# Prompt-layer work placed inside two long latent attentions; one layer-1 attention takes its keys in two passes

**Profiler page.** One profiled execution on the slowest core, in us unless ns is written; L12 is line 12 of the kernel. 1 busy time (PEld: TensorE's weight loads), 2 busy tenths in 40 slices (PEclk: granted clock), 3 DMA queues, 4 the chain that ended last, 5 costly groups with the idle time before them and its releaser, 6 DMA issues.

```text
span 1139.4 us, 21127 instructions; the slowest of 8 cores (1127.2 to 1139.4 us)
## 1 busy us (share of the span) xinstructions
PE 868.2 (76%) x7894; PEld 442.2 (39%) x7996; DVE 521.0 (46%) x955; ACT 622.5 (55%) x800; POOL 353.2 (31%) x405
## 2 busy tenths in 40 slices
PE   2466875777989898998888765598667797888765
PEld 0155433334434444444433343353343343344332
DVE  0047765373365345634632134447646634553113
ACT  0156323015778777777874676723222266777981
POOL 2134430242432244034322122355026134404004
PEclk9988998689999999999988977889878888999897
DMA  8899301840400000000035759324000002000001
GB/s 210 270 260 185 103 1 28 107 70 18 123 1 2 1 11 1 2 1 11 1 65 177 222 53 205 59 36 94 1 1 1 1 2 102 1 2 38 38 1 74
DMA packets 41061, 73.51 MB, mean 65 GB/s; under 512 B 8896, under 2 KB 17344, under 8 KB 40960
## 3 DMA queue, kind: packets, MB, share of 16 engines
q1 hardware_dynamic: 27360, 52.07, 15.0%
q0 software_dynamic: 13600, 20.09, 12.2%
HBM read 78.85 MB, written 9.45 MB: 78 GB/s over the span
## 4 chain that ended last, share of the span: by engine, by line
PE 50%; DVE 14%; ACT 12%; issue 10%; DMA 8%; POOL 4%; SPq 2%; DVEq 1%; ACTq 0%; POOLq 0%
PE pp L613 10%; PE pp L650 9%; PE pp L749 7%; PE pp L718 7%; ACT pt L950 6%; PE pp L565 5%; DMA wo<-w_ada 3%; PE pp L586 3%; DVE R L1002 2%; ACT xn L829 2%; PE pp L481 2%; SPq L1596 2%; PE pp L501 2%; PE pp L524 1%; PE pp L542 1%
## 5 line engine op out<-in xcount | busy, mean ns | idle before, releaser
L950 ACT ACTIVATE pt<-pp 128x1024 bf16<-128x1024 f32 x448 | 435.4, 1022 | 163.0 <-PE pp L718 144.6
L613 PE MATMUL pp<-xn,wi 128*128 128x512 bf16 x730 | 180.9, 391 | 11.5 <-DVE R L1159 7.1
L1471 POOL TENSOR_TENSOR xb<-R,xb 128x512 f32<-128x512 f32 x56 | 71.0, 1270 | 195.8 <-DVE R L1226 193.5
L749 PEld LDWEIGHTS pp<-V,pt 128*128 128x128 bf16 x2368 | 84.6, 100 | 64.6 <-issue 61.3
L613 PEld LDWEIGHTS pp<-xn,wi 128*128 128x128 bf16 x768 | 71.9, 100 | 88.8 <-issue 10.1
L749 PE MATMUL pp<-V,pt 128*128 128x65 bf16 x2368 | 103.2, 198 | 1.7 <-ACT pt L950 1.7
L1226 DVE TENSOR_TENSOR R<-pp,gbc 128x512 f32<-128x512 f32 x64 | 44.0, 690 | 112.4 <-PE pp L650 112.4
L718 PE MATMUL pp<-qg,KT 64*128 64x512 bf16 x576 | 92.5, 398 | 0.2
L565 PE MATMUL pp<-wi,xn 128*128 128x512 bf16 x237 | 67.4, 420 | 11.4 <-DVE qg L1124 7.7
L501 PE MATMUL pp<-identb,R 128*128 128x128 bf16 x480 | 44.2, 264 | 41.5 <-DVE R L1002 25.4
L1398 POOL TENSOR_TENSOR rs<-ss,half 128x8 f32<-128x8 f32 x42 | 73.0, 1737 | 8.9 <-POOL ss L1391 8.7
(11 more groups left out here) (165 smaller groups left out, 1202.7 us busy)
## 6 DMA issues: line engine op xcount, KB each, us to landing
wo<-w_ada SPq DMA_DIRECT2D x48, 256.0 KB, 7.0
xb<-xs SPq DMA_DIRECT2D x4, 2048.0 KB, 18.8
wi<-w_in POOLq DMA_DIRECT2D x2, 3072.0 KB, 52.7
qg<-w_ada SPq DMA_DIRECT2D x24, 256.0 KB, 4.4
R<-w_ada SPq DMA_DIRECT2D x24, 256.0 KB, 6.2
wi<-w_in POOLq DMA_DIRECT2D x4, 1024.0 KB, 27.2
ys<-xb SPq DMA_DIRECT2D x8, 512.0 KB, 2.6
mixf<-rows POOLq DMA_DIRECT2D x13, 256.0 KB, 8.5
```

What stands on the lines that cost most here:

```text
L613: mm = first(e.matmul(banks[b], lhsT=wi[:, k, FEATS[name]:FEATS[name] + 128], rhs=xn[:, k, :], start=(k == 0), stop=(k == 7)))
L749: mm = e.matmul(banks[4 + ab][:, 66 * i:66 * i + 65], lhsT=pt[:, idx % NPT, ab * 512 + i * 128:ab * 512 + (i + 1) * 128], rhs=V[:, vt, ab, ...
L950: e.activation(out=pt[:, idx % NPT, :], in_=pp[:, st * 512:(st + 2) * 512], func=AF.Exp, scale=0.125)._wait_ge(*at("st", a, idx)).then_inc ...
L1471: e.tensor_tensor(out=x, in0=R3[:, m % 2, :], in1=x, op=ALU.add)._wait_ge(*at("dve_om", t, i, nn)).then_inc(*up("pool_acc", t, i, nn))
```

**Timings so far.**

| what | value |
|---|---|
| time, median of 3 | 1150.73 us (1149.43 to 1153.65) |
| profiled execution, span of its slowest core | 1139.4 us |
| span of the other cores | 1127.2 to 1139.1 us |
| TensorE matmul busy | 868.2 us, 76% |
| ScalarE busy | 622.5 us, 55% |
| VectorE busy | 521.0 us, 46% |
| GpSimd busy | 353.2 us, 31% |
| mean granted TensorE clock | 0.905 |
| chain that ended last | PE 50%, DVE 14%, ACT 12%, issue 10%, DMA 8%, POOL 4% |

**Task.**

```python
def _layer(x, mod, ...):
    shift, scl, gate = jnp.split(mod, 3, axis=-1)
    xn = _rmsnorm(x, norm_g) * (1 + scl) + shift
    proj = xn @ w_in                      # 1024 -> 2816
    q, k, v, z_a, h_c, b_c, c_c, z_c, u_p, z_p = jnp.split(proj, SPLIT_IDX, axis=-1)
    ...                                   # q, k: head RMSNorm; latent ones: rotary, cached context keys and values behind
    attn = _attend(q, k_all, v_all) * jax.nn.silu(z_a)
    conv = b_c * _short_conv(c_c * h_c, conv_w, conv_b) * jax.nn.silu(z_c)
    pool = _pool_mix(u_p, pool_w, pool_scale) * jax.nn.silu(z_p)
    out = jnp.concatenate([attn, conv, pool], axis=-1) @ w_out
    return x + gate * out, k, v

for l in range(DEPTH):                    # prompt: mod from silu(c_ctx) @ w_ada[l] + b_ada[l]
    h, k_l, v_l = _layer(h, ..., None, None, None)
for l in range(DEPTH):                    # latent: mod from silu(c) @ w_ada[l] + b_ada[l]
    z, _, _ = _layer(z, ..., angs, cache_k[:, l], cache_v[:, l])
```

**Patch.**

- `P0` and `P1` lose their stages. Their projections and output projections become filler in the attentions of `S0[1]` and `S1[1]`, and their 8 attention items stand between the second and third head pair of those attentions (`SEGMENTS`).
- The stage ahead of the first latent attention keeps the keys and only 11 of the 20 projection tiles of `S0[0]`. The other nine, the two late modulation pieces of layer 0 and all six of layer 1 go into the attention of `S0[0]` (`woven`, `MODS`).
- The first projections of `S1[0]` go into the attention of `S0[3]`. The attention of `S1[0]` runs its first two head pairs over 14 key tiles, and over the last four key tiles at its end; the partial sums are kept in `part` and added. The fourth key group of layer 1 is made inside that attention, and its row statistics are taken tile by tile.
- Query and gate buffers become three instead of two, the prompt has its own key buffer and rows in `xb`, and the modulation weights pass through `wo` in both layers. The load of the `Z` and feature weights (`WF`) is issued behind the key phase; before, it was issued with that of the `Q` weights.
- The order of the two layer-1 query groups is turned round, and `COST` is changed.

```diff
-S1 = [("S", 1, g) for g in (1, 0)]
-STEPS = [P0] + S0 + [P1] + S1
-PARITY = {t: i % 2 for i, t in enumerate(STEPS)}
-ROPE_ORDER = K0 + S0 + K1 + S1
+S1 = [("S", 1, g) for g in (0, 1)]
+LATENT = S0 + S1
+PARITY = {t: i % 2 for i, t in enumerate(LATENT)}
+PARITY[P0] = PARITY[P1] = 2
...
-COST = {"MA": 5, "MT": 5, "N": 2, "KV": 8, "KT": 1, "Q": 8, "QT": 1, "Z": 8, "H": 3, "f": 8, "PO": 1, "O": 8, "CK": 1, "AT": 1}
+COST = {"MA": 9, "MT": 8, "N": 3, "KV": 8, "KT": 1, "Q": 8, "QT": 1, "Z": 8, "H": 5, "f": 8, "PO": 1, "O": 8, "CK": 1, "AT": 1}
...
+def buffers_from(t):
+
+    if t[0] == "P":
+        return [P0] if t == P1 else []
+    i = LATENT.index(t)
+    return [LATENT[i - 2]] if i >= 2 else []
...
+def woven(main, groups):
+
+    u, at = [], 0
+    for i, x in enumerate(main):
+        u.append(x)
+        while at < len(groups) and (at + 1) * len(main) <= (i + 1) * len(groups):
+            u += groups[at]
+            at += 1
+    return u + [x for g in groups[at:] for x in g]
+
+
+def in_groups(mods):
+
+    g = []
+    for u in mods:
+        if u[0] == "MA" and u[3] == 0:
+            g.append([])
+        g[-1].append(u)
+    return g
+
+
...
+ALL_KEYS = tuple(range(18))
+FIRST_KEYS = (12, 13, 14, 15, 8, 9, 10, 11, 0, 1, 2, 3, 16, 17)
+LAST_KEYS = (4, 5, 6, 7)
+SHORT = [(P0, j, (0, 1)) for j in range(4)], [(P1, j, (0, 1)) for j in range(4)]
+LONG = {t: [(t, j, ALL_KEYS) for j in range(4)] for t in LATENT}
+SEGMENTS = dict(LONG)
+SEGMENTS[S0[1]] = LONG[S0[1]][0:2] + SHORT[0] + LONG[S0[1]][2:4]
+SEGMENTS[S1[0]] = [(S1[0], 0, FIRST_KEYS), (S1[0], 1, FIRST_KEYS), (S1[0], 2, FIRST_KEYS + LAST_KEYS), (S1[0], 3, ALL_KEYS),
+                   (S1[0], 0, LAST_KEYS), (S1[0], 1, LAST_KEYS)]
+SEGMENTS[S1[1]] = LONG[S1[1]][0:2] + SHORT[1] + LONG[S1[1]][2:4]
+
...
+def turned_at(a):
+
+    out, n = {}, len(attention_items(a))
+    for end, s in segment_ends(a).items():
+        if ends_head(a, s) and end < n:
+            short = s + 1 < len(SEGMENTS[a]) and len(SEGMENTS[a][s + 1][2]) == 2
+            out[end + (1 if short else 3)] = SEGMENTS[a][s][0:2]
+    return out
+
...
+MODS = in_groups(mod_units(0, (4, 5))) + in_groups(mod_units(1, range(6)))
+QB, QD = query_units(S0[1]), query_units(S0[2])
...
 PROGRAM = [
-    (None, [("S", K0[0]), ("W3", 0), ("S", K0[1])] + mod_units(0, (0, 1, 2, 3)) + norm_units(K0[0])
-     + key_phase(K0, P0, (K0[2], K0[3], P0), True) + [("RL", S0[0]), ("KX", P0), ("KV", P0, 0), ("KV", P0, 1), ("KT", K0[3]),
-                                                      ("KC", P0), ("CK", 0)] + proj_units(P0, [("KT", P0)])),
-    (P0, halo_units(S0[0]) + norm_units(S0[0]) + proj_units(S0[0])[0:2]),
-    (None, mod_units(0, (4, 5)) + [("AT", P0, 3)] + proj_units(S0[0])[2:]),
-    (S0[0], [("Y", S0[1])] + halo_units(S0[1]) + norm_units(S0[1])[1:] + out_units(P0) + [("by", 20), ("RL", S0[1])] + proj_units(S0[1])),
-    (S0[1], [("Y", S0[2])] + halo_units(S0[2]) + [("AT", S0[0], 3)] + norm_units(S0[2])[1:] + out_units(S0[0]) + [("by", 20), ("RL", S0[2])]
-     + proj_units(S0[2])),
-    (S0[2], [("Y", S0[3])] + halo_units(S0[3]) + [("AT", S0[1], 3)] + norm_units(S0[3])[1:] + out_units(S0[1]) + [("by", 20), ("RL", S0[3])]
-     + proj_units(S0[3])),
-    (S0[3], [("W1",), ("S", K1[0]), ("AT", S0[2], 3)] + mixed_units(out_units(S0[2]), mod_units(1, range(6))) + [("by", 20), ("RL", K1[0]), ("RL", K1[1]), ("RL", K1[2])]
-     + mod_units(1, range(6))[5:] + [("by", 46)]
-     + norm_units(K1[0]) + [("W3", 1), ("S", K1[1]), ("CK", 1)] + key_phase(K1[0:3], None, (K1[2],)) + [("S", P1)]),
-    (None, [("Y", P1), ("AT", S0[3], 3), ("N", P1, 0), ("N", P1, 1)] + out_units(S0[3]) + [("N", P1, 2), ("N", P1, 3)]
-     + [("W2",), ("KT", K1[2]), ("RL", K1[3]), ("RL", S1[0]), ("KX", P1), ("KV", P1, 0), ("KV", P1, 1),
-        ("S", K1[3]), ("KC", P1)] + proj_units(P1, [("KT", P1)])),
-    (P1, norm_units(K1[3]) + [("KV", K1[3], 0), ("KV", K1[3], 1)]),
-    (None, [("RM", K1[3]), ("KC", K1[3]), ("AT", P1, 3)] + halo_units(S1[0]) + proj_units(S1[0], [("KT", K1[3])])),
-    (S1[0], [("Y", S1[1])] + halo_units(S1[1]) + norm_units(S1[1])[1:] + out_units(P1, True) + [("by", 20), ("RL", S1[1])] + proj_units(S1[1])),
-    (S1[1], [("AT", S1[0], 3)] + out_units(S1[0], True) + [("by", 20)]),
+    (None, [("S", K0[0]), ("WQ", 0), ("S", K0[1])] + mod_units(0, (0, 1, 2, 3)) + norm_units(K0[0])
+     + key_phase(K0, (K0[2], K0[3]), True) + [("WF", 0)] + halo_units(S0[0]) + [("CK", 0)] + query_units(S0[0], [("KT", K0[3])])),
+    (S0[0], [("RL", S0[1])] + woven(feature_units(S0[0]) + [("Y", S0[1])] + halo_units(S0[1]) + normed_units(S0[1]) + QB[0:14], MODS)
+     + QB[14:] + [("S", P0)] + feature_units(S0[1])),
+    (S0[1], [("AT", S0[0], 3), ("Y", P0)] + out_units(S0[0]) + normed_units(P0) + [("KV", P0, 0), ("KV", P0, 1), ("KC", P0)] + proj_units(P0, [("KT", P0)])
+     + [("by", 34), ("RL", S0[2]), ("Y", S0[2])] + halo_units(S0[2]) + normed_units(S0[2]) + QD[0:9] + [("by", 48)] + out_units(P0) + QD[9:]
+     + feature_units(S0[2])),
+    (S0[2], [("AT", S0[1], 3)] + out_units(S0[1]) + [("RL", S0[3]), ("Y", S0[3])] + halo_units(S0[3]) + normed_units(S0[3]) + proj_units(S0[3])),
+    (S0[3], [("W1",), ("S", K1[0]), ("AT", S0[2], 3), ("Y", K1[0]), ("RL", K1[0]), ("RL", K1[1])] + out_units(S0[2])[0:4] + normed_units(K1[0])
+     + out_units(S0[2])[4:8] + [("RL", K1[2]), ("RL", S1[0]), ("W3", 1), ("S", K1[1]), ("CK", 1)] + key_phase(K1[0:3], (K1[2],))
+     + [("Q", S1[0], 0), ("RM", S1[0]), ("Z", S1[0], 0), ("KT", K1[2]), ("Q", S1[0], 1), ("QC", S1[0], 0), ("Q", S1[0], 2), ("QC", S1[0], 1), ("QT", S1[0], 0),
+        ("Q", S1[0], 3), ("QC", S1[0], 2), ("QT", S1[0], 1), ("QC", S1[0], 3), ("Z", S1[0], 1), ("QT", S1[0], 2), ("Z", S1[0], 2),
+        ("QT", S1[0], 3)]),
+    (S1[0], [("AT", S0[3], 3), ("RL", K1[3])] + [x for i in range(4) for x in out_units(S0[3])[2 * i:2 * i + 2] + [("S", K1[3], i)]]
+     + [("W2",), ("Z", S1[0], 3), ("Y", K1[3])]
+     + normed_units(K1[3]) + [("RL", S1[1]), ("KV", K1[3], 0), ("KV", K1[3], 1), ("RM", K1[3]), ("KC", K1[3])]
+     + halo_units(S1[0]) + [("f", S1[0], "zp1"), ("f", S1[0], "zp0"), ("KT", K1[3]), ("by", 40)]
+     + feature_units(S1[0], ("u1", "u0")) + halo_units(S1[1]) + [("S", P1), ("Q", S1[1], 0), ("RM", S1[1]), ("Q", S1[1], 1), ("QC", S1[1], 0),
+        ("Z", S1[1], 0), ("Q", S1[1], 2), ("QC", S1[1], 1), ("QT", S1[1], 0), ("Z", S1[1], 1), ("Q", S1[1], 3), ("QC", S1[1], 2), ("QT", S1[1], 1),
+        ("Z", S1[1], 2), ("QC", S1[1], 3), ("QT", S1[1], 2), ("Z", S1[1], 3), ("QT", S1[1], 3)]),
+    (S1[1], [("AT", S1[0], 1), ("Y", P1)] + out_units(S1[0], True) + normed_units(P1) + [("KV", P1, 0), ("KV", P1, 1), ("KC", P1)]
+     + proj_units(P1, [("KT", P1)]) + [("by", 34)] + [("f", S1[1], x) for x in ("zp1", "zp0", "u1", "u0")] + [("by", 48)]
+     + out_units(P1, True) + feature_units(S1[1], ())),
     (None, [("AT", S1[1], 3)] + out_units(S1[1], True)),
 ]
...
+        KT0, V0 = kv0[:, 0:2304], kv0[:, 2304:2304 + 18 * 132].rearrange("p (t v d) -> p t v d", t=18, v=2)
+        KTP, VP = kvp[:, 0:512], kvp[:, 512:512 + 4 * 132].rearrange("p (t v d) -> p t v d", t=4, v=2)
+        xn2 = kv0[:, 0:4096].rearrange("p (k n) -> p k n", k=8)
...
+        part = [lastf[:, 3056 + 520 * j:3056 + 520 * (j + 1)].rearrange("p (v i d) -> p v i d", v=2, i=4) for j in range(2)]
...
+        strips = gbc[:].rearrange("p (s c) -> p s c", s=2)
+        wp = wo[:].rearrange("p k c -> p (k c)").bitcast(F32).rearrange("p (s c) -> p s c", s=8)
...
+                if t == TILED:
+                    wait(("pool_acc", S0[3], i, 1))
+                elif i == 0:
+                    wait(*xready(t))
...
+                    if not ends_head(a, s):
+                        e.tensor_copy(out=part[j], in_=o[:, :, :, 0:65]).then_inc(*up("dve_o", a, s))
+                        return
+                    for x, k in heads_before(t, j):
+                        wait(("dve_at", x, k), ("acc", x, "at", k))
+                    src = o
+                    if not whole_segment(t, j, kts):
+                        src = part[j]
+                        e.tensor_tensor(out=src, in0=o[:, :, :, 0:65], in1=src, op=ALU.add).then_inc(*up("dve_o", a, s))
...
                 elif kind == "W3":
-                    if u[1] == 0:
-                        wait(("pe_ma", 0, 3, 0))
                     weights_in(u[1], ("Q", QO, KO), ("Z", ZAO, HCO), ("F", HCO, IN_W))
+                elif kind == "WQ":
+                    wait(("pe_ma", 0, 3, 0))
+                    weights_in(0, ("Q", QO, KO))
+                elif kind == "WF":
+                    weights_in(0, ("Z", ZAO, HCO), ("F", HCO, IN_W))
                 elif kind == "W2":
...
-            rows_in(xp0, xp_d).then_inc(*up("d_xp", 0))
             e.dma_start(out=ptab[:], in_=ptab_d).then_inc(*up("d_ptab"))
             wait(("d_wiF", 0))
             pieces_in(0, 4)
-            new_keys(P0)
+            wait(("dve_yb", K0[1], 3))
```

(89 more changed lines are left out.)

455 lines of the change are left out of this document (220 added, 235 removed).

**Estimate beforehand.** From the first latent attention on, TensorE was taken to bound the kernel. Front 196, middle 828 (813 plus 15) and tail 32 us made a span of 1056; 11 us above it gave 1067 us, range 1035 to 1110.

**Outcome.** The kernel now needs 7.7% more time.

The changed kernel took 1235.45 us (median of 4, 1234.7 to 1246.33), against 1150.08 us for the kernel before: a ratio of 1.077, with a 95% interval of 1.072 to 1.082. It is 85 us slower. The span of its slowest core is 1233.0 us, and of the others 1216.8 to 1227.5 us; the mean granted clock is 0.879 on that core, against 0.906 on the slowest core before.

The account below looks back on a forecast made before the run.

Parts of the forecast that it names:

- the first attention starts near 196 us instead of 268: Front: keys end near 121 us, weights land near 166, eleven tiles take near 30, so attention starts near 196.
- the gaps go when the work stands between attention items, and TensorE stays 92% busy: Work from ahead of 268 us and from 743 to 908 us moves between attention items, losing its gaps; 92% use.
- 748 of 813: Middle, from the first latent attention to the tail: near 748 us of matmuls, taking 813 us at 92% use.
- matmul time falls by 17 us, with fewer norms and a higher clock: Middle: near 17 us of matmul time go with two norms no longer made twice and the higher clock.
- 15 us for modulation and key groups in plain order: Middle: 15 us added for modulation and three key groups in plain order in attentions that wait for their loads.
- the measured time stands 11 us above the span: Whole kernel: a span of 1056 us plus 11 us gives a measured time of 1067 us.
- the slower side: Six attention stages: plain-order fillers stop in-order TensorE; at 72% use, time near 1278 us; slower by over 0.5%: chance 0.03.

**Why the prediction was wrong.**

**The main cause.** The change is 85 us slower because the work it moves into the attentions costs more there than it did alone. Outside the attentions the program became 257 us shorter; the six attentions became 350 us longer, for 241 us more of matmul time. The extra work thus ran at 69% TensorE use (241 of 350), while the two stretches that it mostly came from had 72% (233 of 323 us). Even at 92% it would have taken 262 us, which is no less than the 257 us that the other stretches gave up. Two things make it dear. First, filler tiles stand so densely that TensorE waits for another engine to empty one of the only two free PSUM banks, and being in order it then makes no scores either: in the attention with the prompt's layer-0 tiles it idles 42 us, about 28 of them in such waits. Density alone does this: in the kernel before, 20 tiles put into 26 attention items instead of about 50, in three attentions, and nothing else, cost 65 us (1151.8 to 1216.8 us), with TensorE 79% busy in the dense part against 89% when spread. Second, chains of dependent steps were moved in with the tiles and still hold TensorE. Of the 109 us of new idle time 49 are in the two attentions that took the prompt's work and 17 in that with the modulation pieces, but 33 are in that with the fourth key group, which has 31 tiles against 28 before, and 10 in S0[2], whose tiles are unchanged. Apart from this, weights asked for too late make up 34 us of the loss: with them asked for ahead of the keys the kernel took 1202 us instead of 1235.

**Step: the first attention starts near 196 us instead of 268.** Right, and 10 us better: it started at 186 us. The gate and feature weights, asked for at 119.8 us, held TensorE until 150 us; they were expected at 166. That estimate was off: it divided their 8.4 MB in memory by 190 GB/s, a rate that counts such loads at half that size; they are 4.2 MB in the profile's count and moved in 29.3 us, at 143 GB/s, so two errors in part cancelled. Asking for them ahead of the keys, as before, took the time from 1235 to 1202 us. So two fifths of the loss are given away here, but the front as a whole still gained 82 us.

**Step: the gaps go when the work stands between attention items, and TensorE stays 92% busy.** This is the step that failed, and its premise with it. The premise was that outside the attentions each projection waits for its own evictions. In the kernel before TensorE idles 48 us between 732 and 908 us, and less than 2 of them stand ahead of projection and output tiles. The long waits are for results that a chain of steps makes, of the attention (L637), the normed rows (L501), the pooling inputs (L623) and, for 6.8 us, the rotated queries, and such a chain goes along when the work is moved (line that waited, releaser, us in total, times, longest):

```profile
PE pp L637 <- DVE att L1300: 11.7, 2, 9.5
PE pp L501 <- DVE R L1002: 7.9, 3, 4.6
PE pp L623 <- DVE R L1205: 7.1, 2, 3.8
```

The 92% came from attentions that held 28 tiles for 72 items, spread evenly. The changed attention of S0[1] is asked for 28 tiles, the prompt's normed rows and its keys within its first 34 items. It took 101 us for these items. The same tiles alone took 72 us when they were given a stretch of their own, and 34 bare items at ScalarE's 0.97 us are 33 us, together 105 us: putting one between the other hid about 4 us. Over all six attentions TensorE was busy 79%, 798 of 1014 us, where 748 of 813 was forecast. At 92% its 798 us would have taken 867, so of the 168 us between forecast and measured time the share is 147; the 50 us more of matmul time are 54 at 92%, and the other terms take 33 off. Taking the prompt's work out again and spreading the other fillers evenly was 21 us faster than the change (1214 us); taking out only the fourth key group's chain was 9 us faster (1226 us). With the prompt's work out but the other fillers uneven it was 8 us slower (1243 us), within the noise of the change, and 29 more than with even ones. So neither "inside" nor "outside" decides; the number of tiles at each item weighs more.

**Step: matmul time falls by 17 us, with fewer norms and a higher clock.** The wrong way. Matmul busy time rose from 868 to 897 us; up to 11 us of that are only the 102 matmul records that the trace of before lacks. The norms did go: 64 of 480 transposes, near 6 us at 0.09 us each. Busy time times mean clock is 787 before (868.2 x 0.906) and 788 after (896.6 x 0.879), so the work is nearly the same, and the rise goes with the lower clock. The clock was expected to rise because work left stretches at 0.84 to 0.86; but the new idle time came into attentions that had run higher. Those of S0[0], S0[1] and S0[2] fell from 0.98 or 0.99 to 0.90, 0.91 and 0.94, and those of layer 1 from 0.92 and 0.94 to 0.85 and 0.89. In one with unchanged tiles (S0[2], 106 us before and 121 after), the chain of halo and normed rows now stands right ahead of the queries instead of ahead of the output tiles:

```profile
602.66 1.00 PE L699 MATMUL pp<-xh,wi 128*128 128x16 bf16 x32 [5.83 <-POOL xh L1549]
```

```profile
600.00:610.00 10.00, 6.03 (x108) 4.31 (x108) 3.14 (x6) 4.41 (x6) 2.51 (x4) 0.68 0.10 28
610.00:620.00 10.00, 8.48 (x97) 4.37 (x95) 3.27 (x6) 8.25 (x11) 1.47 (x2) 1.00 0.01 2
```

(the timeline of the changed kernel, then its windows: length, TensorE busy, and the granted clock third from last.) TensorE idles for the chain from 596.8 to 602.7 us, and the granted clock, a mean of its two levels of 1.2 and 2.4 GHz, falls from 0.98 in the ten microseconds ahead of 600 us to 0.68 in the ten behind, and is back at 1.00 after.

**Step: 15 us for modulation and key groups in plain order.** Too small. The attention with eight modulation pieces took 163 us for 136 us of matmuls (83%), with 10.6 us of waits for their weights; at 92% it would have taken 148. But the attention with three key groups still took 143 us, against 146 before with six modulation pieces more and seven query tiles fewer, and the one with the fourth key group 167 us against 111. That dependent chains stand among dense tiles is argued from their waits; only the fourth group was measured apart, and it is worth 9 us.

**Step: the measured time stands 11 us above the span.** Too large. Where both are known for one execution, the time is 1.5 to 1.7 us above the span of its slowest core (1234.7 and 1233.0 us here). The 11 us of the kernel before set the median of other executions against one profiled execution, so they are no launch overhead but the spread between executions.

**Step: the slower side.** The forecast named the right mechanism, fillers that stop the in-order TensorE, and gave it a chance of 3%, with 72% use as its price. The use came to 79%, with more matmul time, and the time to 1235 us. That the mechanism was already to be read in the kernel before, in the stage whose keys were said to leave TensorE 56% busy, should have weighed more than one good row at 92%. (Of that row's 83 us the last 11 lie behind the attention; inside it, from 660 to 732 us, the use was 45.6 of 72 us, 63%.)

**What stays open.** The 109 us of new idle time inside the attentions are not divided exactly between full banks and chains. Two banks instead of eight cost 7 to 10 us for each 30 tiles outside an attention (1262 against 1243 us); what the exponentials ahead of the evictions add was seen in the timeline and not measured alone. Early weights and even fillers were not run together, and with the prompt's work apart and the fillers even the kernel is still 62 us slower than before; if the 34 us of the early weights added in full, some 28 us would stay without an experiment that shows their cause.

**What to carry to other kernels.**

Before moving work into the gaps of a busy loop, count the tiles that will stand at each item of the loop, and compare with a stretch of the same density; a share of 92% measured at 0.4 tiles an item says nothing of 0.8. A filler costs a buffer until it is evicted, and with few free buffers and in-order engines it holds up the loop itself, so spread fillers evenly. Before blaming buffers for a gap, see what ends each wait: a gap that a chain of dependent steps makes moves along with the work. Ask for weights early: one load moved behind a phase cost 34 us here.

**What the runs showed of the hardware.**

- A short idle spell costs beyond itself: the granted clock fell to 0.68 in the ten microseconds from 600 us, after TensorE had idled from 596.8 to 602.7 us, and over the program 17 to 28 us more of matmul time went with a mean clock of 0.879 instead of 0.906.
- The early load of the gate and feature weights (8.4 MB in memory) hardly delayed the keys: with the loads in the first 121 us at 213 GB/s instead of 168, both versions had TensorE busy 54 us there, and the last step on the keys started at 120.1 us instead of 118.6.
- For a load that converts from 4 to 2 bytes an element, the profile's sizes and rates are those of the 2-byte side: 8.4 MB stood in its rows as 4096 KB.
